# Encoder layer on eight cores: tokens in a circle from the own ones on, decays of the gated attention from running sums on VectorE, narrower rank weights

**Trace summary.** One profiled execution on the slowest core, in us unless ns is written; L12 is line 12 of the kernel. 1 busy time (PEld: TensorE's weight loads), 2 busy tenths in 40 slices (PEclk: granted clock), 3 DMA queues, 4 the chain that ended last, 5 costly groups with the idle time before them and its releaser, 6 DMA issues.

```text
span 783.8 us, 7070 instructions; the slowest of 8 cores (774.2 to 783.8 us)
## 1 busy us (share of the span) xinstructions
PE 546.5 (70%) x3083; PEld 246.2 (31%) x3083; DVE 172.6 (22%) x332; ACT 67.7 (9%) x119; POOL 97.9 (12%) x71
## 2 busy tenths in 40 slices
PE   1897999998998888678665556755664150096665
PEld 1544665654775633122100101101032150071000
DVE  3122000003021001000000001005838998700001
ACT  2234111000020011010000000101030000010000
POOL 0000000000000000000000000000421576805320
PEclk9897888888799789898755755856566555557555
DMA  8999997999999999999999999999999999999992
GB/s 253 337 341 340 336 310 242 317 344 347 342 329 329 344 345 349 334 324 348 346 350 320 345 343 348 335 334 342 350 343 311 348 341 347 331 315 318 346 338 105
DMA packets 36558, 256.03 MB, mean 327 GB/s; under 512 B 4712, under 2 KB 4840, under 8 KB 5896
## 3 DMA queue, kind: packets, MB, share of 16 engines
q1 hardware_dynamic: 27056, 190.93, 72.0%
q0 software_dynamic: 9472, 64.66, 24.2%
HBM read 259.18 MB, written 0.26 MB: 331 GB/s over the span
## 4 chain that ended last, share of the span: by engine, by line
DMA 53%; PE 34%; DVE 7%; ACT 3%; issue 1%; POOL 1%; SPq 0%; POOLq 0%; DVEq 0%; ACTq 0%
PE psum L445 33%; DMA weight_ring<-w_in 15%; DMA weight_ring<-peer_v,expert_index_once 8%; DMA weight_ring<-peer_u,expert_index 7%; DMA weight_ring<-w_out 7%; DMA weight_ring<-w_ple_gate 7%; DMA weight_ring<-w_proj_a 3%; DVE weight_ring L1415 3%; DMA weight_ring<-w_proj_b 3%; DMA weight_ring<-peer_wq 3%; DMA x_normed<-x_in 1%; DVE h_features L1348 1%; POOL weight_ring L422 1%; DVE decay_logs L1085 1%; PE psum L461 1%
## 5 line engine op out<-in xcount | busy, mean ns | idle before, releaser
L445 PE MATMUL psum<-weight_ring,h_features 128*32 128x256 f32 (+2 forms) x832 | 121.6, 576 | 9.2 <-DMA weight_ring<-w_in 9.2
L445 PE MATMUL psum<-h_features,weight_ring 128*128 128x160 f32 (+2 forms) x544 | 120.4, 389 | 8.7 <-DMA weight_ring<-w_in 8.7
L445 PEld LDWEIGHTS psum<-h_features,weight_ring 128*128 128x128 f32 (+1 forms) x544 | 102.9, 217 | 33.2 <-DMA weight_ring<-w_in 11.1
L445 PE MATMUL psum<-weight_ring,transposed_a 128*32 128x512 f32 x384 | 77.1, 897 | 46.9 <-DMA weight_ring<-w_ple_gate 19.6
L422 POOL DMA_INDIRECT weight_ring<-peer_u,expert_index x32 | 55.6, 1737 | 368.4 <-PE psum L445 325.8
L1415 DVE SCALAR_TENSOR_TENSOR weight_ring<-weight_ring,x_normed 128x2048 f32<-128x2048 f32 x32 | 72.7, 2292 | 23.6 <-DMA weight_ring<-peer_u,expert_index 23.5
L445 PE MATMUL psum<-decay_logs,decays 128*128 128x32 f32 (+2 forms) x160 | 30.8, 385 | 64.3 <-DVE decay_logs L1407 47.4
L445 PE MATMUL psum<-weight_ring,expert_weight_sel 128*32 128x512 f32 x256 | 52.0, 924 | 25.4 <-DMA weight_ring<-peer_v,expert_index_once 24.3
L445 PEld LDWEIGHTS psum<-weight_ring,h_features 128*32 128x32 f32 (+1 forms) x832 | 33.6, 127 | 83.1 <-issue 64.4
L445 PEld LDWEIGHTS psum<-decay_logs,decays 128*128 128x128 f32 (+1 forms) x160 | 30.3, 292 | 67.7 <-issue 47.5
L436 POOL DMA_INDIRECT weight_ring<-peer_v,expert_index_once x32 | 40.2, 1257 | 48.6 <-PE psum L445 26.2
(11 more groups left out here) (209 smaller groups left out, 288.6 us busy)
## 6 DMA issues: line engine op xcount, KB each, us to landing
weight_ring<-w_in SPq DMA_DIRECT2D x104, 1024.0 KB, 20.7
weight_ring<-w_proj_b SPq DMA_DIRECT2D x16, 1024.0 KB, 24.3
weight_ring<-w_out SPq DMA_DIRECT2D x16, 1024.0 KB, 26.3
weight_ring<-peer_wq SPq DMA_DIRECT2D x16, 1024.0 KB, 25.5
weight_ring<-w_ple_gate SPq DMA_DIRECT2D x16, 1024.0 KB, 25.8
weight_ring<-w_proj_a SPq DMA_DIRECT2D x8, 1024.0 KB, 25.5
x_normed<-x_in SPq DMA_DIRECT2D x4, 512.0 KB, 8.8
weight_ring<-w_ple SPq DMA_DIRECT2D x2, 1024.0 KB, 37.5
```

The lines of the kernel that those rows point to most:

```text
L445: return pe.matmul(dst, lhs, rhs, start=start, stop=stop, skip_group_check=True)
```

**Starting point.**

- time, median of 3 runs: 783.65 us (783.52 to 784.25)
- span of the profiled execution, slowest core: 783.8 us (cores 774.2 to 783.8)
- busy: PE, PEld, DVE, ACT, POOL: 546.5, 246.2, 172.6, 67.7, 97.9 us
- bytes moved, mean rate: 256.03 MB, 327 GB/s
- chain that ended last, by engine: DMA 53%, PE 34%, DVE 7%, ACT 3%

**Task.**

```python
GRID_W, GLA_HEADS, GLA_DK, GLA_GATE_RANK, GLA_TAU, GLA_CHUNK = 64, 4, 256, 16, 16.0, 64

def gla_chunked(q, k, v, log_a, include_diag):
    ...
    b = jnp.cumsum(log_a.astype(f32).reshape(bsz, h, n, c, dk), axis=3)
    b_last = b[:, :, :, -1:, :]
    q_dec = qc * jnp.exp(b)
    k_intra = kc * jnp.exp(-b)
    k_state = kc * jnp.exp(b_last - b)
    ...

def reference(...):
    h = layer_norm(x, ln_emb_g, ln_emb_b)              # 256 tokens x 2048
    z = h @ w_in[i] + b_in[i]
    (na_q, na_k, na_v, g_q, g_k, g_v, g_out, gk_f_lr, gk_b_lr, gate_a, gate_b) = jnp.split(z, ...)
    y_na = neighbourhood_attention(...)                # windows of 4 rows x 16 columns of the 4 x 64 grid
    la_f = to_heads(log_sigmoid(gk_f_lr @ gla_gk_up_f[i] + gla_gk_bias_f[i]) / GLA_TAU, GLA_HEADS)
    la_b = to_heads(log_sigmoid(gk_b_lr @ gla_gk_up_b[i] + gla_gk_bias_b[i]) / GLA_TAU, GLA_HEADS)
    o_f = gla_chunked(gq, gk, gv, la_f, True)
    o_b = jnp.flip(gla_chunked(jnp.flip(gq, 2), ..., jnp.flip(la_b, 2), False), 2)
    ...                                                # norm, gates, projections, layer norm, experts
```

**Modification.**

- Each core's tokens stand in a circle: its own 32 first, then those that follow, in rising or (for cores whose tokens lie in the right half of a row of the grid) falling order. The host orders the inputs, and for the falling cores swaps the two directions of GLA.
- `decay_exponents` and its table go. VectorE runs a scan (`tensor_tensor_scan`) along the tokens of all eight feature blocks of a direction at once, with a 0 at the start of each run; differences of the sums are formed on VectorE, and ScalarE takes Exp of 6 long stretches, where it took 16 short ones.
- The keys of the neighbourhood attention are read with 4 runs of 40 columns; for its values GpSimd copies the near tokens into contiguous places.
- The rank weights lose their padding: 32 columns, not 64; two products of 16 columns for each block of features, where there was one of 64.

```diff
-K_SUMS = K_PART + 1
-K_COLS = K_SUMS + BLOCKS * 2 * DECAY_W
+K_COLS = K_PART + 1
...
                 if m == "rank":
-                    return slot(AT[m, k], 0, KC * 64), w_rank
-
-                return slot(AT[m, k], 0, GLA_K, 32 * k, 32 * (k + 1)), decay_up[k]
+                    return slot(AT[m, k], 0, KC * 2 * RANK), w_rank
+
+                return slot(AT[m, k], 0, GLA_K, 32 * k, 32 * k + RANK + 1), decay_up[k]
...
+            pool.wait_ge(decay_taken, 5)
+            pool.wait_ge(feat_act, 4)
+            pool.wait_ge(feat_dve, 4)
+            for k in range(KC):
+                h = h_t[:, k * T:(k + 1) * T].rearrange("p (r c) -> p r c", c=GRID_W)
+                pool.tensor_copy(near_of(k).rearrange("p (r c) -> p r c", c=OWN), h[:, :, 0:OWN]).then_inc(near_ready, 1)
+                pool.tensor_copy(far_of(k).rearrange("p (r c) -> p r c", c=NEAR_COLS - OWN), h[:, :, OWN:NEAR_COLS]).then_inc(near_ready, 1)
...
                 for k in range(KC):
-                    ins = mm(bank(0, 0, T, 0, 64), slot(AT["rank", 0], k * 64, (k + 1) * 64), h_t[:, k * T:(k + 1) * T],
-                             k == 0, k == KC - 1)
+                    for d in range(2):
+                        a = (2 * k + d) * RANK
+                        ins = mm(bank(0, 0, T, 32 * d, 32 * d + RANK), slot(AT["rank", 0], a, a + RANK),
...
                         for n in range(2):
                             a = j * (D // 2) + n * FW
-                            mm(bank(n), h_t[:, kk * T:kk * T + P], slot(pos, a, a + FW), kk == 0, last)
+                            mm(bank(n), near_of(kk), slot(pos, a, a + FW), kk == 0, last)
...
-                        ins = mm(bank(fb // 2, o, o + tokens), slot(pos, a, a + P), h_t[:, kk * T:kk * T + tokens],
-                                 kk == 0 and fb % 2 == 0, last)
+                        if m == "nk":
+                            dst, src = by_near(bank(fb // 2, o, o + tokens)), by_row(kk)[:, :, 0:NEAR_COLS]
+                        else:
+                            dst, src = bank(fb // 2, o, o + tokens), h_t[:, kk * T:kk * T + tokens]
+                        ins = mm(dst, slot(pos, a, a + P), src, kk == 0 and fb % 2 == 0, last)
...
-            def decay_exponents(n):
-
-                d, fb = n // KB, n % KB
-                name = f"decay{n}"
-                pe.wait_ge(logs_ready, 2)
-                pe.wait_ge(tables_landed, 16)
-                short_free(pe, name)
-                for tb in range(BLOCKS):
-                    a = (d * BLOCKS + tb) * GLA_K + fb * P
-                    ins = mm(bank(short_bank(name), 0, DECAY_W), logs[:, a:a + P], decay_sums(tb, d), tb == 0, tb == BLOCKS - 1)
-                ins.then_inc(short_done, 1)
...
-            for n in range(2 * KB):
-                after[first + n].append(lambda n=n: decay_exponents(n))
...
-            act.wait_ge(logs_ready, 2)
-            for n in range(2 * KB):
-                name = f"decay{n}"
-                wait_short(act, name)
-                taken(name, act.activation(decay[:, n * DECAY_W:(n + 1) * DECAY_W], bank(short_bank(name), 0, DECAY_W),
-                                           ACT.Exp, scale=1.0 / TAU))
...
+            act.wait_ge(logs_scanned, 1)
+            act.activation(from_own[:, :, 0:OWN], sum_own[:, :, 0:OWN], ACT.Exp, scale=-1.0 / TAU)
+            act.activation(from_own[:, :, T:DECAY_W], sum_own[:, :, 0:OWN], ACT.Exp, scale=1.0 / TAU).then_inc(decay_taken, 1)
+            act.wait_ge(exponents_ready, 1)
+            act.activation(from_own[:, :, OWN:T], from_own[:, :, OWN:T], ACT.Exp, scale=1.0 / TAU).then_inc(decay_taken, 1)
...
+            dve.wait_ge(same_run_set, 1)
+            for d in range(2):
+                dve.wait_ge(logs_ready, d + 1)
+                v = logs[:, d * half:(d + 1) * half]
+                dve.tensor_tensor_scan(v, k_t[:], v, 0.0, ALU.mult, ALU.add).then_inc(logs_scanned, 1)
...
+            dve.tensor_tensor(from_own[:, :, OWN:T], sum_own[:, :, T - 1:T].to_broadcast([P, KB, T - OWN]), sum_own[:, :, OWN:T],
+                              ALU.subtract).then_inc(exponents_ready, 1)
```

More of the change, by code:

```diff
@@ L46 @@
 DECAY_W = T + OWN
-NEAR = T // GRID_W * (OWN + WIN_C // 2)
+NEAR_COLS = OWN + WIN_C // 2
+NEAR = T // GRID_W * NEAR_COLS
 FAR = NEAR - P
@@ L108 @@
 LIGHT_BANK = {m: 4 + n % 2 for n, m in enumerate(LIGHT)}
-SHORT = ([f"decay{n}" for n in range(2 * KB)] +
-         ["gq_t", "nq_t", "att", "att_t", "h_own", "row_sums"] +
+SHORT = (["gq_t", "nq_t", "att", "att_t", "h_own", "row_sums"] +
          [f"att_h{n}" for n in range(KC // 4)] +
@@ L268, in mask, with near_of, far_of, decay_by_block @@
             return m.unsqueeze(2).to_broadcast([P, BLOCKS, GLA_HEADS, OWN])
-        def decay_sums(tb, d):
-            a = K_SUMS + (tb * 2 + d) * DECAY_W
-            return const[:, a:a + DECAY_W]
+        def near_of(k):
+            return logs[:, k * P:(k + 1) * P]
+        def far_of(k):
+            a = 2688 + k * FAR if k < 12 else 3712 + (k - 12) * FAR
+            return logs[:, a:a + FAR]
+        def decay_by_block(d):
+            return decay[:, d * KB * DECAY_W:(d + 1) * KB * DECAY_W].rearrange("p (f c) -> p f c", c=DECAY_W)
+        def scanned_by_block(d):
+            return logs[:, d * KB * T:(d + 1) * KB * T].rearrange("p (f t) -> p f t", t=T)
         def folded_table(name, a=0, b=FW):
@@ L312, in encoder_layer @@
         log_done, logs_ready, decayed = sem("log_done"), sem("logs_ready"), sem("decayed")
+        logs_scanned, exponents_ready, decay_taken = sem("logs_scanned"), sem("exponents_ready"), sem("decay_taken")
+        same_run_set, near_ready = sem("same_run_set"), sem("near_ready")
         short_done = sem("short_done")
@@ L473, in low_rank @@
                 for k in range(KC):
-                    ins = mm(bank(0, 0, T, 0, 64), slot(AT["rank", 0], k * 64, (k + 1) * 64), h_t[:, k * T:(k + 1) * T],
-                             k == 0, k == KC - 1)
+                    for d in range(2):
+                        a = (2 * k + d) * RANK
+                        ins = mm(bank(0, 0, T, 32 * d, 32 * d + RANK), slot(AT["rank", 0], a, a + RANK),
+                                 h_t[:, k * T:(k + 1) * T], k == 0, k == KC - 1)
                 ins.then_inc(tile_used, 1)
@@ L486, in expand @@
                 r = slice(32 * d, 32 * d + RANK + 1)
-                for tb in range(BLOCKS):
-                    for n in range(2):
-                        ins = mm(bank(2 * tb + n), rank_t[r, tb * P:(tb + 1) * P],
-                                 slot(AT["up", d], n * FW, (n + 1) * FW, r.start, r.stop), True, True)
+                for fb in range(KB):
+                    o = fb % 2 * T
+                    ins = mm(bank(fb // 2, o, o + T), slot(AT["up", d], fb * P, (fb + 1) * P, r.start, r.stop), rank_t[r, :],
+                             True, True)
                 ins.then_inc(tile_used, 1)
@@ L524, in light, with by_row, by_near @@
                 ins.then_inc(tile_used, 1)
+            def by_row(kk):
+                return h_t[:, kk * T:(kk + 1) * T].rearrange("p (r c) -> p r c", c=GRID_W)
+            def by_near(t):
+                return t.rearrange("p (r c) -> p r c", c=NEAR_COLS)
             def heavy(m, k):
@@ L537, in heavy @@
                 arrive(pos)
+                if m == "nv" and k == 0:
+                    pe.wait_ge(near_ready, 2 * KC)
                 for j in range(2):
@@ L543, in heavy @@
                             a = j * (D // 2) + n * FW
-                            mm(bank(n), h_t[:, kk * T:kk * T + P], slot(pos, a, a + FW), kk == 0, last)
+                            mm(bank(n), near_of(kk), slot(pos, a, a + FW), kk == 0, last)
                         for q in range(FOLD):
                             a = j * (D // 2) + q * FAR_V
-                            ins = mm(bank(2, 0, FAR_V, FAR * q, FAR * (q + 1)), h_t[:, kk * T + P:kk * T + NEAR],
+                            ins = mm(bank(2, 0, FAR_V, FAR * q, FAR * (q + 1)), far_of(kk),
                                      slot(pos, a, a + FAR_V), kk == 0, last)
@@ L563, in turn @@
                 ins.then_inc(short_done, 1)
-            def decay_exponents(n):
-                d, fb = n // KB, n % KB
-                name = f"decay{n}"
-                pe.wait_ge(logs_ready, 2)
-                pe.wait_ge(tables_landed, 16)
-                short_free(pe, name)
-                for tb in range(BLOCKS):
-                    a = (d * BLOCKS + tb) * GLA_K + fb * P
-                    ins = mm(bank(short_bank(name), 0, DECAY_W), logs[:, a:a + P], decay_sums(tb, d), tb == 0, tb == BLOCKS - 1)
-                ins.then_inc(short_done, 1)
             def gla_att():
                 pe.wait_ge(decayed, 1)
+                pe.wait_ge(tables_landed, 16)
                 b = short_bank("att")
@@ L923, in _ @@
             act.wait_ge(tile_used, AT["rank", 0] + 1)
-            act.activation(rank_t[0:64, :], bank(0, 0, T, 0, 64), ACT.Identity,
```

(99 more changed lines are left out.)

**Effect.** About level: a run takes 0.29% less time than it did.

The changed kernel takes 782.95 us (median of 10 runs, 780.8 to 784.19), the kernel before 784.51 us beside it: ratio 0.9971, 95% interval 0.9957 to 0.9985. Timed once more beside the last experiments, the ratio was 0.9965 (0.9947 to 0.9984). So the change wins about 2.3 to 2.8 us. It is faster, but 9.0 us were forecast, and the time lies outside the range of 770 to 780 us.

What follows compares the result with a forecast made beforehand. The prediction took the weight transfers, not TensorE, to bound the kernel: 783.65 us less 6.2 us of stall from the nine-slot ring and 2.8 us of bytes gave 774.7 us, range 770 to 780 us.

Steps and rivals of the forecast that it cites:

- The transfers set the end, not TensorE: Whole kernel: weight transfers run full almost from start to last slice, so the end hangs on them, though TensorE is busy.
- All 6.2 us of the stall come back: Between 110 and 135 us: taking 27 us of work off TensorE ahead of the stall gives back all 6.2 us.
- Bytes count by their sum, at 340 GB/s: Loads of constants, rank weights and two decay tables: 0.97 MB less to move, worth 2.8 us once the ring no longer stalls.
- The products of the rank take what they took: Rank products on TensorE: twice as many, 16 columns wide in two overlapping column groups; a pair takes what one took.
- scans and copies count nothing: Scans on DVE, nearly idle from 68 to 120 us, and GpSimd's copies, due only with the values' tiles: no time counted.
- The strongest way to the other side: Rank product pairs run serially, up to 8.0 us; low rate isn't the ring's; only bytes won: 788.9 us; slower 0.05.

**Why the prediction was wrong.**

The main cause of the measured outcome: the change without one detail is worth 5.6 us (4.0 to 7.3), and that detail, the cut of the two decay tables from 32 to 17 rows, costs 2.9 us of it (0.7 to 5.1). A load of 17 rows is written by one DMA engine, which then lags behind the 15 others, and each later tile lands when the last engine is through. With the tables left at 32 rows, and all else of the change in place, the kernel took 780.8 us beside 786.0 us of the kernel before (ratio 0.9928, 0.9907 to 0.9949); as it was made, 783.7 us (0.9965).

**"The transfers set the end, not TensorE" was right.** DMA's share of the chain that ended last went from 53% to 62%. TensorE's busy time fell from 546.5 to 533.1 us, the span by far less; putting 16 jobs of the same size as the removed sums of logs back on TensorE, on dense data, took the kernel with 32-row tables from 780.8 to 785.7 us, and in that run it was the cores whose queue ran dry that fell behind.

**"All 6.2 us of the stall come back" is the first step that failed: its size.** The stall is the stretch from 110 to 135 us in which TensorE, always busy, freed no slot of the ring in time for the next transfers. The mechanism was right, the stall was gone on all eight cores (DMA share 0.99 to 1.00 from 100 to 150 us). But the term was read on one core of one profile, the slowest, with 0.88 in that stretch. The eight cores had 0.88 to 0.98, a mean loss of 2.5 us. The slowest core is likely to be slowest in part because its stall was the longest: it used the first tile of `w_ple_gate` at 529.7 us, the mean of the eight was 525.4. The seven others can't gain what they hadn't lost. With 2.5 us in place of 6.2 and 2.5 us for the 0.85 MB that are saved with 32-row tables, the sum is 5.0 us, and 5.6 us (4.0 to 7.3) were measured. The agreement is one of size: the 2.5 us come from one profiled execution, and the 5.6 us from another chip, on which the kernel before has no profile.

**"Bytes count by their sum, at 340 GB/s" is the second step that failed.** The forecast counted the 15 rows less of each table as 120 KB saved, 0.4 us. They made the changed kernel 2.9 us slower than it is with 32 rows. A tile has landed when the last of 16 DMA engines has written its part. Each engine's part is a step of the tile's semaphore. These steps show the last engine 0.4 us behind the 15 others in the kernel before, and 6.8 us behind in the changed one, in two steps of 3.3 to 4 us, at the times when the two tables are loaded. The arithmetic fits one engine: 17 rows of 4 KB are 69.6 KB; a sixteenth of 340 GB/s is 21.25 GB/s; that is 3.3 us for each table, 6.6 us for both. The Trainium skill, page "DMA: Bandwidth & Descriptors", section "Why a DMA increments its semaphore by 16 and not by 1", says that a load is split over the largest number of engines up to 16 that divides the outermost size on both its sides, here the rows; by that 32 rows go to 16 engines and 17 to one. The trace agrees: each 17-row table landed with a single step of its semaphore on all eight cores, each 32-row table with 16, and each of the two steps of the lag has the size of one table on one engine. Back at 32 rows, the last engine was 0.3 us behind.

**Where the engine's lag is paid.** The 15 others work on ahead, up to nine tiles, so the DMA share reads 1.00 from 100 to 560 us and shows nothing. At the first tile of `w_ple_gate` the changed kernel had moved 3.7 MB beyond what TensorE had been able to use, the kernel before 1.05 MB. In a second profile of the changed kernel the lag began at 6.5 us and shrank to 2.9 us by 500 to 560 us, with 3.0 MB moved beyond that tile; with 32 rows, on the same chip, it was 1.9 MB, and the tile was used 3.0 us earlier. So what is paid at the end is less than the 6.6 us of the two loads. Then, from 590 to 640 us, slots come free only as VectorE is done with gathered rows; as I read it, the engines that are ahead idle there, since the share falls to 0.84 to 0.92 on the eight cores. That is the give-back, 4 to 8 us of a queue that had seemed to be ahead. With 32 rows seven of eight cores have 0.96 to 0.99 there. But this idling isn't the mark of 17 rows alone, as the run below under what stays open has it too.

**Why the same 17 rows cost the kernel before only 1.1 us** (787.2 beside 786.0 us, ratio 1.0014): its stall, as I read it, lets the lagging engine catch up. On the six cores with the stall the lag fell from 4 to 7 us to under 1.5 us at 110 to 200 us; on the two cores without, it stayed above 6 us up to 350 us. The change took away the pause that would have hidden its own flaw. The times alone don't show that the price differs, as their intervals, 0 to 2.3 us here and 0.7 to 5.1 us in the changed kernel, overlap.

**"The products of the rank take what they took" and "scans and copies count nothing" were right**: 8.0 us for both forms of the rank products; the scans took 4.4 us each between 64 and 76 us, with TensorE's first product on the decays at 202 to 206 us, and GpSimd's copies were done by about 90 us, while the values' tiles come behind 280 us.

**The strongest way to the other side** that was named, pairs of rank products one after another and 788.9 us, didn't happen. The one that did, a narrow load written by one engine alone, wasn't named.

**What stays open.** With 32 rows and the other 0.85 MB of loads put back, the kernel took 783.1 us, ratio 0.9992 (0.9977 to 1.0008). It moved the bytes of the kernel before, its stall was gone on all eight cores (DMA share 1.00 from 100 to 150 us), and the last engine was 0.7 us behind the 15 others at 60 to 200 us. By the 2.5 us of the stall, 0.9968 would follow, which lies just outside the interval. Set against the 0.9928 without those 0.85 MB the quotient says the same: 3.0 to 7.1 us for bytes worth 2.5 us. Its trace has the engines as a whole drifting further apart: the last step of a tile came 10.7 us behind the first at 500 to 560 us (4.9 in the kernel before, 7.8 with 32 rows alone), the first tile of `w_ple_gate` was used at 525.7 us with 2.7 MB moved beyond it, and the DMA share at 590 to 640 us was 0.84 to 0.96. Whether this drift takes back part of what the stall's end wins, whether those bytes cost more than their share, or whether the two chips differ (the kernel without the 0.85 MB ran on another), wasn't tried further. So it is shown what the 17 rows cost and that a stall costs time; how the 5.6 us divide into stall and bytes is not.

**What to carry to other kernels.**

Read a stall's size on all cores, not on the slowest one of a profile, and forecast with their mean or median. Look at the row count of every load, small ones too: a load of 17 rows here held one DMA engine 3.3 us, and every later tile waited for that engine, while the DMA share stayed at about 1.00; padding to 32 rows moved more bytes and was 2.9 us faster. When transfers are the limit, compare the MB moved with the MB that the consumer has been able to use: a growing surplus is a sign that one engine lags, or that all drift apart.

**What the runs showed of the hardware.**

- DMA engines that share the transfers drift apart, and more so with a deep lead: with nine tiles of lead and 32-row tables the last step of a tile's semaphore came 3.6 us behind the first at 60 to 200 us and 7.8 us at 500 to 560 us; with a lead of 5 tiles (and 17-row tables) it was 2.0 and 2.5 us. The lead of 5 was 1.4% slower all the same.
- TensorE's granted clock seems to have hung on the data. The same 16 jobs with a nearly empty moving matrix kept 0.99 to 1.00 (2.4 GHz) from 70 to 100 us on all cores; with dense data six of eight cores had 0.80 to 0.87 there and 0.81 from 100 us on, two had 1.00, and the kernel before had 0.79 to 0.81 on all. The Trainium skill, page "TensorE: Matmul & The Clock Gate", section "Part 1: The HAM clock gate", names 13/16 of the clock, for the whole die, in all-core dense products and says of ablations that "zeroed inputs run unthrottled". The traces agree in the level (0.81, and about 1.00 with a matrix that is mostly, not wholly, zeros). They differ in the reach: cores 4 and 5 kept 1.00 while cores 6 and 7 of the same die had 0.80 and 0.81. The two runs were on different chips, so the data may not be all that differed. For an experiment this matters: work put back with easy data isn't the work that was taken out.
- A scan of 128 x 2048 f32 on VectorE took 4.41 us, 2.15 ns a column of 128 values, nearly twice the 2.29 us of a subtraction of that size.
